# Six moves of work between queues and places in a two-block kernel: splits, a series, a unit order, a branch step

### Which function is being tuned?

```python
# block 1
for layer in range(2):
    mix = hybrid_mixer(x, ...) if layer == 0 else recurrent_mixer(x, ...)
    x = layer_norm(DN_ALPHA * x + mix, ln1_g[layer], ln1_b[layer])
    x = layer_norm(DN_ALPHA * x + sqrelu_mlp(x, w1, w2), ln2_g[layer], ln2_b[layer])

def recurrent_mixer(x, w_in, conv_w, conv_b, w_a, b_a, w_x, b_x, lam, w_out):
    xr, gate = split_cols(x @ w_in, (1024, 1024))
    xr = causal_dwconv(xr, conv_w, conv_b)                    # 4 taps
    r = sigmoid(blocks(xr) @ w_a + b_a); i = sigmoid(blocks(xr) @ w_x + b_x)
    log_a = -8.0 * r * softplus(-lam)
    h = scan(exp(log_a), sqrt(-expm1(2 * log_a)) * (i * xr))
    return (h * gelu(gate)) @ w_out

# block 2: xl = x, xc = ctx
for i in range(2):
    last = i == 1
    hl = modulate(rmsnorm(xl, g_pre_mix[i]), ml[0], ml[1]); hc = the same of xc
    zl = hl @ w_in[i]
    zc_kv = hc @ w_in[i][:, KV_START:ROPE_END]                # layer 0: all of w_in
    k_c, v_c = mla_keys_values(zc_kv, ...); k_l, v_l = mla_keys_values(zl[..., KV_START:ROPE_END], ..., rope)
    y_l = mix_stream(zl, concat(k_c, k_l), concat(v_c, v_l), ...)
    # mix_stream: attention of 8 heads, a gated convolution branch of 31 taps with layernorm and silu,
    # and a short convolution b * conv(c * h) of 3 taps; each rmsnormed, joined, times w_o
    xl = xl + ml[2] * rmsnorm(y_l, g_post_mix[i])
    xl = xl + ml[5] * rmsnorm(sqrelu_mlp_2(modulate(rmsnorm(xl), ml[3], ml[4]), w_mlp_in[i], w_mlp_out[i]))
    if not last: the same for xc
```

### Which lines change?

Six moves: (1) in the first quarter of each MLP, VectorE splits the low half four units ahead instead of three, and so it does in the recurrent layer's first units; (2) the recurrent layer's series of lam (softplus) is computed in the hybrid block, and ScalarE takes the first convolution tap and 8 high halves there; (3) LayerNorm's centering and squares go in five pieces of 2, 2, 2, 1 and 1 blocks instead of eight; (4) layer 1 of block 2 takes kv and kr as its last input units, behind b0 and b1, and its key rotation stands between the two halves of the queries' projection; (5) layer 0's last branch step comes one head later on each engine; (6) at the start the first weight unit is loaded ahead of x, and ScalarE makes x's high halves before the conditioning's Silu.

```diff
--- before.py
+++ after.py
@@ -101,7 +101,7 @@
 NATIVE = [*range(U_RGELU, U_RGELU + KT), *range(U_L2B, U_L2B + L1_NATIVE)]
 SPLIT_UNITS = [u for u in range(UNITS) if u not in NATIVE]
 SPLIT = {u: n for n, u in enumerate(SPLIT_UNITS)}
-ACT_HI = list(range(SPLIT_SLOTS, 14)) + [*range(U_L2 + SPLIT_SLOTS, U_L2 + L2_IN + 3 + KT), *range(U_L2B + L1_NATIVE + SPLIT_SLOTS, U_L2B + L2_IN + 3 + KT)]
+ACT_HI = list(range(SPLIT_SLOTS, 14)) + [*range(U_REC + SPLIT_SLOTS, U_REC + KT + SPLIT_SLOTS), *range(U_L2 + SPLIT_SLOTS, U_L2 + L2_IN + 3 + KT), *range(U_L2B + L1_NATIVE + SPLIT_SLOTS, U_L2B + L2_IN + 3 + KT)]
 LAST_SPLIT = len(SPLIT_UNITS)
 LATE = 4
 LATE_UNITS = [U_L2B - LATE + j for j in range(LATE)]
@@ -731,13 +731,13 @@
             unit(pe, u, x_hi, x_lo, SEQ)
 
     def hyb_act(act, link):
+        act.wait_ge(x_loaded, 16)
+        for k in range(KT):
+            nc.scalar.activation(x_hi[:, k, 0:SEQ], x[:, k, 0:SEQ], ACT.Copy).then_inc(split_hi, 1)
         act.wait_ge(consts_set, 1)
         act.wait_ge(par_loaded, 16)
         other_set()
         nc.scalar.activation(cond[:, :, COND_AT:COND_AT + 2], pcol("cond", 0, 2 * KT).rearrange("p (k s) -> p k s", s=2), ACT.Silu).then_inc(flag("cond_set"), 1)
-        act.wait_ge(x_loaded, 16)
-        for k in range(KT):
-            nc.scalar.activation(x_hi[:, k, 0:SEQ], x[:, k, 0:SEQ], ACT.Copy).then_inc(split_hi, 1)
         exp_set()
         nc.scalar.activation(row(EXP_A, 0, 4), pcol("a_log", 0, 4), ACT.Exp).then_inc(flag("exp_abs"), 1)
 
@@ -786,6 +786,9 @@
                 nc.scalar.activation(row(EXP_ABS), row(ABS), ACT.Exp).then_inc(flag("exp_abs"), 1)
                 exp_set()
                 nc.scalar.activation(row2(BETA), h_lg[:, :, 0:4], ACT.Exp, scale=-1.0).then_inc(flag("exp_abs"), 1)
+                act.wait_ge(flag("abs_ready"), 2)
+                exp_set()
+                nc.scalar.activation(r_lam[:, 1, :], r_lam[:, 0, :], ACT.Exp).then_inc(flag("exp_abs"), 1)
             if u == 8:
                 act.wait_ge(flag("gb_ready"), 1)
                 exp_set()
@@ -923,6 +926,8 @@
                 link(nc.vector.tensor_copy(h_lg[:, :, :].rearrange("p t c -> p (t c)"), psum[:, 4, 0:16]))
                 link(nc.vector.tensor_tensor(row2(A_IN), h_lg[:, :, 4:8], bc(pcol("dt_bias", 0, 4), 2), ALU.add))
                 nc.vector.scalar_tensor_tensor(row(ABS), row(A_IN), -1.0, row(A_IN), ALU.mult, ALU.min).then_inc(flag("abs_ready"), 1)
+                lam = pcol("lam", 0, KT)
+                nc.vector.scalar_tensor_tensor(r_lam[:, 0, :], lam, -1.0, lam, ALU.mult, ALU.min).then_inc(flag("abs_ready"), 1)
             if u == 3:
                 log_decay()
             if u == 7:
@@ -1024,6 +1029,7 @@
                 last = nc.vector.tensor_tensor(part, part, by, ALU.mult)
             last.then_inc(flag("a_probs"), 1)
 
+        rec_constants_dve(dve, link)
         maxima(0)
         dve.wait_ge(flag("o_rstd"), 1)
         nc.vector.tensor_tensor(h_o, cells(5, 4, SEQ), h_rs[:, :, :], ALU.mult).then_inc(flag("o_read"), 1)
@@ -1121,10 +1127,12 @@
         exp_set()
         nc.scalar.activation(rstd[:, 0:T], stat[:, 0:T], ACT.Exp, scale=-0.5).then_inc(flag("norm_rstd"), 1)
 
+    CENTERED = [(0, 2), (2, 4), (4, 6), (6, 7), (7, 8)]
+
     def squares_act(act, n, T, src, name, at, place=None):
-        for k in range(KT):
-            act.wait_ge(flag(name), at + k + 1)
-            nc.scalar.activation(sq[:, k, 0:T], src[:, k, 0:T], ACT.Square).then_inc(flag("norm_sq"), 1)
+        for a, b in CENTERED if name == "centered" else [(k, k + 1) for k in range(KT)]:
+            act.wait_ge(flag(name), at + b)
+            nc.scalar.activation(sq[:, a:b, 0:T], src[:, a:b, 0:T], ACT.Square).then_inc(flag("norm_sq"), b - a)
         if place:
             next_mods_act(act, place)
 
@@ -1220,8 +1228,9 @@
 
         T = SEQ
         dve.wait_ge(flag("mean_ps"), ln + 1)
-        for k in range(KT):
-            nc.vector.scalar_tensor_tensor(y[:, k, 0:T], bank(4, T), -1.0 / D, y[:, k, 0:T], ALU.mult, ALU.add).then_inc(flag("centered"), 1)
+        for i, j in CENTERED:
+            mean = bank(4, T).unsqueeze(1).broadcast_to([P, j - i, T])
+            nc.vector.scalar_tensor_tensor(y[:, i:j, 0:T], mean, -1.0 / D, y[:, i:j, 0:T], ALU.mult, ALU.add).then_inc(flag("centered"), j - i)
         if s is not None:
             dve.wait_ge(flag("norm_rstd"), n + 1)
             scaled_dve(dve, s, T, y, x)
@@ -1375,7 +1384,10 @@
                 link(nc.vector.tensor_tensor(relu2[:, j % 2, 0:T], relu[:, j % 2, 0:T], relu[:, j % 2, 0:T], ALU.mult))
                 nc.vector.tensor_tensor(hid_lo[:, j, 0:T], relu2[:, j % 2, 0:T], hid_hi[:, j, 0:T].bitcast(F32),
                                         ALU.subtract).then_inc(flag("hidden_ready"), 1)
-                next_lo(dve, first + j)
+                if i:
+                    next_lo(dve, first + j)
+                elif j < KT - 1:
+                    next_lo(dve, first + j + 1)
             if m == 2 and i == 1:
                 take_sums(dve, 2)
                 coef_dve(dve, link, 1)
@@ -1449,18 +1461,20 @@
     GATED_SPLITS = {5: (0, 1), 6: (2, 3), 7: (4, 5, 6, 7)}
 
     def rec_act(act, link, s):
-        act.wait_ge(flag("abs_ready"), 2)
-        exp_set()
-        nc.scalar.activation(r_lam[:, 1, :], r_lam[:, 0, :], ACT.Exp).then_inc(flag("exp_abs"), 1)
         act.wait_ge(flag("pads_set"), 1)
         for k in range(KT + 1):
             if k < KT:
                 u = U_REC + k
                 wait_unit(act, u)
                 nc.scalar.activation(r_pad[:, k, B_TAPS - 1:], bank(u % BANKS, SEQ), ACT.Copy).then_inc(drained[u % BANKS], 1)
+                wait_drained(act, u)
+                nc.scalar.activation(r_x[:, k, :], r_pad[:, k, 0:SEQ], ACT.Identity, scale=pcol("rec_conv", k * B_TAPS),
+                                     bias=pcol("rec_conv_b", k)).then_inc(flag("r_first"), 1)
             if k:
                 act.wait_ge(flag("r_conv"), k)
                 nc.scalar.activation(r_hi[:, k - 1, :], r_x[:, k - 1, :], ACT.Copy).then_inc(flag("r_hi_ready"), 1)
+            if k < KT:
+                next_hi_act(act, u)
         for b in range(GATES):
             u = U_GATES + b
             wait_unit(act, u)
@@ -1499,12 +1513,8 @@
     SCAN_LOS = [3, 5, 7]
     GATED_LOS = {3: (0,), 4: (1,), 5: (2,), 6: (3,), 7: (4, 5, 6, 7)}
 
-    def rec_dve(dve, link, s):
-        nc.vector.memset(r_pad[:, :, 0:B_TAPS - 1], 0.0).then_inc(flag("pads_set"), 1)
-        dve.wait_ge(flag("pads_set"), 1)
-
+    def rec_constants_dve(dve, link):
         lam = pcol("lam", 0, KT)
-        nc.vector.scalar_tensor_tensor(r_lam[:, 0, :], lam, -1.0, lam, ALU.mult, ALU.min).then_inc(flag("abs_ready"), 1)
         dve.wait_ge(flag("exp_abs"), 4)
         log1p_series(link, r_lam[:, 1, :], r_lam[:, 2, :], r_lam[:, 3, :], r_lam[:, 4, :])
         link(nc.vector.tensor_scalar(r_lam[:, 0, :], lam, -1.0, 0.0, ALU.mult, ALU.max))
@@ -1512,15 +1522,18 @@
         link(nc.vector.tensor_scalar(r_lam[:, 4, :], r_lam[:, 2, :], -8.0, None, ALU.mult))
         nc.vector.tensor_scalar(r_lam[:, 5, :], r_lam[:, 2, :], -4.0, None, ALU.mult).then_inc(flag("log_decay"), 1)
 
+    def rec_dve(dve, link, s):
+        nc.vector.memset(r_pad[:, :, 0:B_TAPS - 1], 0.0).then_inc(flag("pads_set"), 1)
+        dve.wait_ge(flag("pads_set"), 1)
+
         def lo(k):
             dve.wait_ge(flag("r_hi_ready"), k + 1)
             nc.vector.tensor_tensor(r_lo[:, k, :], r_x[:, k, :], r_hi[:, k, :].bitcast(F32), ALU.subtract).then_inc(flag("r_ready"), 1)
 
         for k in range(KT):
             u = U_REC + k
-            wait_drained(dve, u)
+            dve.wait_ge(flag("r_first"), k + 1)
             tap = lambda j: pcol("rec_conv", k * B_TAPS + j)
-            link(nc.vector.tensor_scalar(r_x[:, k, :], r_pad[:, k, 0:SEQ], tap(0), pcol("rec_conv_b", k), ALU.mult, ALU.add))
             for j in range(1, B_TAPS):
                 last = nc.vector.scalar_tensor_tensor(r_x[:, k, :], r_pad[:, k, j:j + SEQ], tap(j), r_x[:, k, :], ALU.mult, ALU.add)
                 if j < B_TAPS - 1:
@@ -1528,7 +1541,8 @@
             last.then_inc(flag("r_conv"), 1)
             if k:
                 lo(k - 1)
-            next_lo(dve, u)
+            if k < KT - 1:
+                next_lo(dve, u + 1)
         lo(KT - 1)
         for b in range(GATES):
             next_lo(dve, U_GATES + b)
@@ -1597,16 +1611,16 @@
     c_sq3 = Region(Y0 + 4 * TB * 4, M0)("c_sq3", [P, 3, TB])
     CONF_TAPS = [(i, j) for i in range(2) for j in range(CONF_K)]
     ORDER = ["g0", "a0", "g1", "a1", "kv", "kr", "q0", "q1", "c0", "h0", "c1", "h1", "b0", "b1"]
-    ORDERS = [ORDER, ORDER[0:4] + ORDER[8:12] + ORDER[6:8] + ORDER[4:6] + ORDER[12:14]]
+    ORDERS = [ORDER, ORDER[0:4] + ORDER[8:12] + ORDER[6:8] + ORDER[12:14] + ORDER[4:6]]
     ABOVE = {5: 8, 6: 9, 7: 10}
     LATE_SUMS = [2, 5]
     LATE_ACT = {2: "lat_hi", 3: "rstd", 4: "squares", 6: "scaled"}
```

(27 more changed lines are left out.)

### What did one profiled run look like?

The page is one execution under the profiler, slowest core; times in us unless marked ns, Lnnn a source line. Parts: engine busy times, 40 slices in busy tenths (PEclk is TensorE's granted clock), DMA queues, the critical chain, the costliest instruction groups (busy, mean ns, idle before and its releaser), DMA issues.

```text
span 1731.1 us, 26810 instructions
## 1 busy us (share of the span) xinstructions
PE 1624.5 (94%) x10898; PEld 1420.1 (82%) x10898; DVE 1155.1 (67%) x1668; ACT 541.2 (31%) x1106; POOL 342.6 (20%) x308
## 2 busy tenths in 40 slices
PE   7998989999899999999888899999999988879997
PEld 6887789998788999988546588888888875679997
DVE  6754877777877788869764574444444778577776
ACT  4434241112333122153575440101012455641112
POOL 1100323332222333300000111111111100023331
PEclk9999999999999999999999999999999989989999
DMA  7843755556655555443101323222222241125551
GB/s 297 283 177 138 255 197 184 187 186 220 229 181 200 182 185 186 170 175 98 61 1 37 134 73 99 96 98 97 97 97 87 73 134 37 63 95 184 184 185 56
DMA packets 69939, 247.53 MB, mean 143 GB/s; under 512 B 7504, under 2 KB 10576, under 8 KB 69712
## 3 DMA queue, kind: packets, MB, share of 16 engines
q1 hardware_dynamic: 69840, 246.18, 41.7%
HBM read 245.10 MB, written 1.05 MB: 142 GB/s over the span
## 4 chain that ended last, share of the span: by engine, by line
PE 73%; DVE 14%; issue 7%; ACT 5%; DMA 1%; POOL 0%; SPq 0%; DVEq 0%; ACTq 0%; POOLq 0%
PE psum L371 20%; PE psum L373 19%; PE psum L372 19%; DVE lo_ring L334 2%; PE psum L1112 2%; PE psum L386 1%; PE psum L387 1%; PE psum L388 1%; DVE c_soft L2125 1%; ACT c_p L1914 1%; DVE r_x L1525 1%; DVE c_conf L2021 1%; DVE c_p L2133 1%; PE psum L486 1%; PE psum L1743 1%
## 5 line engine op out<-in xcount | busy, mean ns | idle before, releaser
L2289 POOL TENSOR_SCALAR hi_ring<-raw_ring 128x1024 fp32r<-128x1024 f32 x304 | 342.4, 1128 | 1366.9 <-PE psum L373 967.3
L334 DVE TENSOR_TENSOR lo_ring<-raw_ring,hi_ring 128x1024 fp32r<-128x1024 f32 x348 | 499.8, 1437 | 60.0 <-POOL hi_ring L2289 23.0
L371 PE MATMUL psum<-x_hi,hi_ring 128*128 128x256 f32 (+1 forms) x1464 | 465.0, 318 | 30.1 <-DVE lo_ring L334 13.6
L372 PE MATMUL psum<-x_lo,hi_ring 128*128 128x256 f32 (+1 forms) x1464 | 459.8, 314 | 0.0
L373 PE MATMUL psum<-x_hi,lo_ring 128*128 128x256 f32 (+1 forms) x1464 | 459.5, 314 | 0.0
L371 PEld LDWEIGHTS psum<-x_hi,hi_ring 128*128 128x128 f32 x1464 | 284.7, 194 | 53.8 <-issue 22.4
L371 PE MATMUL psum<-hid_hi,hi_ring 128*128 128x256 f32 (+1 forms) x992 | 303.3, 306 | 0.0
L373 PE MATMUL psum<-hid_hi,lo_ring 128*128 128x256 f32 (+1 forms) x992 | 302.1, 305 | 0.0
L372 PE MATMUL psum<-hid_lo,hi_ring 128*128 128x256 f32 (+1 forms) x992 | 301.2, 304 | 0.0
L372 PEld LDWEIGHTS psum<-x_lo,hi_ring 128*128 128x128 f32 x1464 | 284.8, 195 | 15.1 <-issue 0.2
L373 PEld LDWEIGHTS psum<-x_hi,lo_ring 128*128 128x128 f32 x1464 | 284.7, 194 | 15.1
(11 more groups left out here) (423 smaller groups left out, 1997.7 us busy)
## 6 DMA issues: line engine op xcount, KB each, us to landing
raw_ring<-weights SPq DMA_DIRECT2D x460, 512.0 KB, 3.3
h_const<-hyb_consts SPq DMA_DIRECT2D x1, 1088.0 KB, 11.6
x<-xT SPq DMA_DIRECT2D x1, 1024.0 KB, 5.8
x<-ctxT SPq DMA_DIRECT2D x1, 1024.0 KB, 17.0
outT<-x SPq DMA_DIRECT2D x4, 256.0 KB, 2.5
shared<-shared_consts SPq DMA_DIRECT2D x1, 398.0 KB, 13.7
par<-params SPq DMA_DIRECT2D x1, 301.5 KB, 6.4
```

Source lines behind the costliest of these rows:

```text
L334: nc.vector.tensor_tensor(lo_ring[:, s, :], raw_ring[:, UNIT_AT[u] % RAW_SLOTS, :], hi_ring[:, s, :].bitcast(F32), ALU.subtract).then_inc( ...
L371: nc.tensor.matmul(bank(u % BANKS, T), w_hi, hi[:, k, 0:T], start=(k == 0), stop=False)
L372: nc.tensor.matmul(bank(u % BANKS, T), w_hi, lo[:, k, 0:T], start=False, stop=False)
L2289: nc.gpsimd.tensor_scalar(hi_ring[:, n % SPLIT_SLOTS, :], raw_ring[:, slot, :], 1.0, 0.0, ALU.mult, ALU.add).then_inc(hi_ready, 1)
```

### How fast was the old version?

| | |
|---|---|
| time, median of 3 | 1733.2 us (1731.16 to 1733.64) |
| profiled execution's own time | 1732.92 us |
| its span | 1731.1 us |
| TensorE matmul busy | 1624.5 us, 94% |
| TensorE weight load busy | 1420.1 us, 82% |
| VectorE busy | 1155.1 us, 67% |
| ScalarE busy | 541.2 us, 31% |
| GpSimd busy | 342.6 us, 20% |
| mean DMA rate | 143 GB/s |
| chain that ended last | TensorE 73%, VectorE 14%, issue 7%, ScalarE 5% |

### What did the forecast say?

TensorE, busy for 94% of the span, was taken to bound the kernel. MLP splits 6 + clock 1 + recurrent layer 5 - series 1 + layer 1 5 + start 1 = 17 us, 1733.2 to 1716.2 us, range 1705 to 1726.

### Faster or slower?

Change in run time: -0.24%.

The changed kernel takes 1729.28 us (median of 20 runs, 1724.19 to 1733.27) against 1732.59 us for the kernel before on the same chips (median of 20, 1729.37 to 1738.34). The ratio is 0.9976, 95% interval 0.9968 to 0.9985: 4.2 us less (1732.59 x 0.0024), where I forecast 17. The profiled execution of after took 1733.27 us, the longest of the twenty, with a span of 1731.5 us, and that of before has a span of 1731.1 us; so the traces say where time moves, and the timed runs how much of it there is.

The account below looks back on a forecast made before the run.

Parts of the forecast that it names:

- That the kernel became faster at all: Whole kernel: the sign of the forecast, with chances faster 0.90, within 0.2% 0.06, slower 0.04.
- First-quarter splits: First quarters of the three 256-column MLPs: the awaited split no longer follows the second hidden block; 2 us each, 6 in all.
- 1 us of clock: First MLP, 236 to 250 us, granted clock 0.76: a little should return with the shorter wait, 1 us in all.
- Recurrent layer: Recurrent layer: shorter VectorE queue and earlier split remove the 4.5 us wait; 7.3 us idle, clock 0.93; 5 us gained.
- 1 for the series: Hybrid block: the series now stands ahead of the softmax maxima, charged as 1 us lost.
- Layer 1, keys last: Layer 1: two b units fill TensorE's 4.6 us wait for the context's split and the half-speed stretch shrinks; 5 us gained.
- Layer 0's step a head later: Layer 0: the later step, together with the wider centering, was put near zero.
- Start, the first weight unit loaded ahead of x: Start: high halves no longer queue behind parameters and Silu, but x lands behind one more weight unit; 1 us gained.
- LayerNorm's centering and squares in wider pieces: LayerNorms: the wider centering, together with layer 0's later step, was put near zero.
- The way I named to the other side: Series delays hybrid softmax, keys last delay layer 1's keys' projection, ScalarE's nine jobs delay convolutions: 20 us given back, 1737 us.

### Why the prediction of 1716 us was wrong

I forecast 17 us less, 1716 us; measured were 4.2 us less, 1729.28 us (ratio 0.9976, 0.9968 to 0.9985). That is one part that gained and others that lost. **The main cause: the recurrent layer's part alone made the kernel 9.2 us faster (ratio 0.9947, 0.9934 to 0.9961), and the other five moves, which I had priced at 13 us together, gave about 5 us back**, 3.8 of them by layer 0's branch step. That the kernel became faster at all, to which I had given 0.90, it owes to the one part that gained more than I gave it.

- **First-quarter splits: 7 us forecast (2 us of each of three MLPs, 1 us of clock), none measured.** With VectorE's splits one unit further ahead, the split that TensorE waits for no longer stands behind the second hidden block's two operations of 1.19 and 1.20 us. The step that failed: I took the wait that this shortens as gained, without following VectorE to the quarter's end. The wait did shrink, from 2.7 to 1.1 us in the first MLP, but two waits of together 2.1 us came for the hidden low halves at the quarter's end, and the sum went from 2.7 to 3.2 us. The reason is VectorE meeting GpSimd, which makes the weights' high halves there. The two operations that I moved take 0.42 us each when no GpSimd pass runs; they were long because four passes lay beside them. With the move the passes meet the split put in their place, which takes 2.05 us instead of 1.22, and the square behind it, 1.25 instead of 0.42.

  Three units ahead, VectorE had idle time in each period of the quarter's second half (2.59, 1.05, 0.71 and 0.71 us), GpSimd's passes fell mostly into it, and every split took 1.22 us; one unit further ahead VectorE works without a pause from 237.5 to 257.8 us, and three of seven low halves in the quarter take 2.05 to 2.10 us, and three of the squares 1.25. The Trainium skill's page "SBUF — State Buffer", section "Who interferes with whom", says that a VectorE instruction with two SBUF inputs contends with a GpSimd instruction that reads SBUF, and calls the shared ports an exclusive lock. This trace agrees: of two such operations the one that begins second takes longer by most of the other (a low half 2.07 us behind a pass that began 0.13 us ahead of it, and a pass 2.08 us behind a low half that began 0.04 us ahead). The proof is a run: with ScalarE making those high halves and nothing else changed, each low half takes 1.22 us, TensorE is busy for 29.00 of 29 us there at full clock, and the kernel takes 1715.17 us, 16.6 less than before. With the splits put back to three ahead it took 1726.64 us, not the 1736 that my price would have made.
- **Recurrent layer: 5 us forecast less 1 for the series, 9.2 measured.** The mechanism was right, its size was not: VectorE's queue in this layer was made shorter and TensorE's waits for it went. TensorE's wait of 4.5 us went, and one of 2.2 us for the gates' values became 0.8; the stretch's granted clock rose from 0.93 to 1.00, 51 x 0.07 = 3.6 us more. I had read both figures, 7.3 us idle and 0.93, and then taken 5. From the second norm to the recurrent gates the kernel with this part alone takes 54.8 us, 62.8 before. The 1 us charged for the series ahead of the hybrid softmax didn't appear: in the kernel with this part alone, VectorE's operation on the coefficients ahead of the first LayerNorm, behind that softmax, begins at 196.94 us, and at 197.99 before.
- **Layer 1, keys last: 5 us forecast, none seen.** I took the 4.6 us wait that the trace puts down to issue as a wait for the context's data, so that units which don't read it would fill it. It ended with VectorE's low half of the third split unit, at 1397.99 us and 1.23 us long, 0.1 us before TensorE went on. That split stands in VectorE's queue behind the context's scaling, whatever unit it belongs to; with b0 in kv's place the wait was 4.8 us. And VectorE bounds the layer: with that split moved ahead, 2.5 us of the wait went, 2.8 us came back at the attention's start, and the kernel took 1731.30 us, not faster. No run put the old order back alone, but the layer, from the norm ahead of it to the sums behind its attention, takes 144.7 us in both kernels with the old order and 144.4 to 145.1 in the six with keys last. The warning that VectorE was busy for 77 of 90 us was in the prediction, and I discounted it to 5 us where it meant none.
- **Layer 0's step a head later: "near zero" forecast, 3.8 us lost.** This step takes the sums of squares of the branch behind its Silu; I hadn't looked at what it sat beside, and put it at nothing. After its Silu ScalarE loads its table again (1.28 us) and then has exponentials and a copy ahead of what TensorE needs. Before, the sums of squares (3.2 us on TensorE) ran in just that time; a head later they don't, and TensorE waits 5.2 us, with the clock down behind it (0.85 in 885 to 930 us, 0.92 before and 0.92 with the step put back). The sums then come where TensorE is needed, and ScalarE and VectorE each wait 3.1 us for it. With the step alone put back the kernel took 1725.26 us (ratio 0.9954, 0.9941 to 0.9968), and the chains of all eight kernels agree: layer 0's attention with the 8 us behind it is 3.1 to 3.6 us longer wherever the step is late.
- **Start, the first weight unit loaded ahead of x: 1 us forecast; LayerNorm's centering and squares in wider pieces: zero.** With both put back the kernel took 1726.85 us (0.9967, 0.9955 to 0.9980), which overlaps with the full change's interval, so their worth in time stays open. Of the centering, TensorE's waits for squares rose from 6.3 to 7.8 us and fell to 6.3 again when it was put back; the pieces have a cost that I put at nothing. At the start TensorE's first wait went from 11.6 to 11.4 us: x landed 8.4 us after its issue instead of 5.8, behind one more weight unit, and so its high halves, which no longer wait for the Silu, began at 9.66 us instead of 10.07.

The way I named to the other side was mostly not what happened: the series delayed nothing and ScalarE's added jobs didn't hold up the convolutions. I had counted nine of these jobs; there are sixteen, eight taps and eight high halves. ScalarE's busy time in the 51 us rose from 19.3 to 38.8 us, and TensorE was idle for 1.5 us only. How the 9.2 us divide between the series, the tap, the high halves and the further split wasn't tried.

### What carries over to other kernels?

Before a queue is made to work further ahead, look at what else runs at that time: the idle gaps of VectorE were where GpSimd's passes fitted, and a queue without gaps met them. An operation that takes three times what its like takes elsewhere is no fixed price: ask what runs beside it before it is moved. When a wait is put down to "issue", look in the other engines' timelines for the operation that ended just ahead of its end, and ask what stands before that one in its queue. A small step between heads or units may be filling another engine's known delay, so check which one before it is moved.

### What did the runs show of the hardware that I had not expected?

- A 128x1024 low half on VectorE (two SBUF inputs) takes 1.22 us alone and 2.05 to 2.10 us beside GpSimd's 1.06 us pass over the same kind of tile, and a 128x256 square goes from 0.42 to 1.25 us: the longer time is the shorter plus 0.8 to 0.9 us of the pass. Which of the two is held up goes by which begins first: a pass that began 0.04 us behind a low half took 2.08 us, and the low half 1.22. Taking eight such passes away in each of three MLPs was worth 12.5 us.
- The granted clock differs between executions of the same code. The first MLP is the same in the kernel before and in the one with the recurrent part alone, and TensorE waits once for 2.7 us in its first quarter in both; over 236 to 265 us the clock was 0.88 in the one and 1.00 in the other. From the norm to the end of the span, their last MLPs, again the same code, took 207.3 and 210.0 us. So a single profile can misstate one stage by 2 to 3 us, which is a reason why the balance by stage and the timed ratios differ by as much.
- A ScalarE table load took 1.28 us with no gap on either side: the square before it ends at 889.22 us, the load runs from 889.23 to 890.51, and the exponential begins at 890.53. The Trainium skill's page "ScalarE: Activation LUTs", section "What ACT_TABLE_LOAD costs", gives 1283 ns for the load and about 1380 ns of drain beside it, 2.66 us in all for a switch; this trace agrees with the first figure and differs from the second, so here a switch is priced at 1.28 us.
